# Last expert of a mixture block in quarters and column halves, the end shared by three engines, overflow tables behind the slot lists

## The chip, the cores and the metric

One core of a Trainium2 chip runs the kernel. The metric is the device time in microseconds. A timed comparison takes the median of several runs; the profile shows one execution, with the span from its first to its last instruction. TensorE is called PE here, VectorE DVE, ScalarE ACT, GpSimd POOL, and SyncE SP.

## The reference, cut to what matters

256 tokens of width 2048 go through one layer: normalise, one input projection, sliding-window attention beside a diagonal state-space mixer, output projection, then a mixture of 32 experts (the top group of four, in it the top two of eight experts per token), and a last norm. All is fp32. What the change touches is the mixture and the last norm:

```python
def hierarchical_moe(h, w_router_group, b_router_group, w_router_expert, b_router_expert,
                     w_gate, w_up, w_down):
    ...
    for g in range(N_EXPERT_GROUPS):
        gate = jnp.einsum('td,edf->tef', t, w_gate[g])
        up = jnp.einsum('td,edf->tef', t, w_up[g])
        wgt = (expert_w * group_mask[:, g:g + 1])[..., None]
        hid = (jax.nn.silu(gate) * up).astype(f32) * wgt
        out = out + jnp.einsum('tef,efd->td', hid.astype(t.dtype), w_down[g],
                               preferred_element_type=f32)
    ...
    x = x + hierarchical_moe(rmsnorm(x, g_norm_ffn), ...)
    return rmsnorm(x, g_final)
```

An expert has gate and up of 2048 x 512 and down of 512 x 2048, 12.58 MB in fp32; the 32 of them are 403 MB.

## The kernel before, in words

The program is written by hand for each engine, with semaphores; the order in the text of an engine's block is its order of execution.

**Routing.** Each (token, chosen expert) pair gets a slot in a list sorted by expert. PE counts the pairs per expert (lines 1543 to 1547), DVE turns counts into slots, PE gathers the tokens into `h_sorted` with one-hot matrices (`gather`, L1555). Ahead of and behind the counting stand dummy matmuls (`keep_busy`, L1538, six and three) on an unused bank. An expert works on a window of 64 slots (`CAP`). Experts with more than 64 pairs have overflow blocks, which would run behind expert 31; the tables for them (`nx_i`, `xexp_i`, `xcol_i`, `xbase_i`, lines 1167 to 1195) are always made. The profiled execution shows 32 blocks, so there was no overflow.

**Scales.** `scales(m)` on PE (L1560) makes, with 4 matmuls each for m = 0 to 3, the factors of each row; m = 0 is for the experts' first windows, the others for overflow. One DVE copy (L1159) takes all of them to `row_scales` and raises `scales_out`, for which ACT waits before silu. `slot_row` (L1197), which the one-hot `place` matrices need, is copied from four other matmuls (L1648); it raises `routed`, for which PE waits before the first `down`, and POOL before it copies expert windows into `hs`.

**An expert on PE.** `gate_and_up`: two halves of 8 chunks, for each chunk a gate matmul (L1592) to partitions 0 to 63 and an up matmul (L1593) to 64 to 127 of PSUM bank 0. Then silu on ACT (L743), the product on DVE (`gate`, L1204), four transposes (`turn`, L1606), a copy on ACT (L747), and `down` (L1615): 16 matmuls into banks 2 and 3. Each fp32 matmul shows as two records. ACT copies the result to `y_hi` (L750), DVE makes the rest `y_lo` (L1219), and `combine` (L1627 and L1628) spreads the rows to the tokens: for each half b of the tokens four banks (4 to 7), which DVE adds to `x1` (`add_rows`, L1211). The combine of expert e - 1 stands in expert e: half b = 0 between gate and up and `turn`, b = 1 behind `turn`.

**Weights.** Six ring slots of 2 MB; an expert's six pieces are GATE_A, UP_A, GATE_B, UP_B (8 chunks each), DOWN_A, DOWN_B (two row chunks each of down, all 2048 columns). SP issues every load in order (`refill`, L388), each behind the semaphore `consumed`, which PE raises once per piece. GATE_A and UP_A of an expert are loaded one expert ahead of the other four. Rows of a load are 16 KB long.

**The end.** Behind the last expert come its combine and adds, b = 0 and then b = 1. ACT squares each added part (L772) with a sum; behind four of them DVE makes the mean (L1239, L1240), ACT the root (L774), DVE the reciprocal (L1242) and two multiplies of 1024 columns (L1247), each followed by a store of 0.5 MB that SP issues (L430).

## Time and profile before

| | before |
|---|---|
| median of 3 timed runs | 1363.61 us (1362.33, 1363.61, 1374.37) |
| profiled execution | 1374.26 us |
| its span | 1372.6 us |
| PE busy | 1234.4 us, 90% of the span |
| DVE, ACT, POOL busy | 35%, 20%, 5% |
| moved by DMA | 454.26 MB, 331 GB/s over the span |
| mean granted PE clock | 0.949 of 2.4 GHz |

In the page's 40 slices of 34.3 us the DMA engines are between 0.1 and 0.9 busy in the first 14, and at 0.9 or more, with 428 or 429 GB/s, from there to the last but one. A granted clock of 1.00 is 2.4 GHz, 0.50 is 1.2 GHz. A busy PE means that matmuls are in flight, not that they run at full speed.

### The profile page before, as it was taken

The numbers are of one execution on the slowest core, as the hardware profiler recorded it, in microseconds if no ns is written. First come the engines' busy times: TensorE is split into PE (matmuls) and PEld (weight loads), VectorE is DVE, ScalarE is ACT, GpSimd is POOL, SyncE is SP. The second block draws the span as 40 slices with busy tenths as digits, with TensorE's granted clock in tenths as the row PEclk, the third lists the DMA queues.
The fourth block names the chain that finished last, engine by engine and source line by source line (L and its number), as shares of the span: only waits on it lengthen the run. The fifth ranks groups of instructions, "written<-read, shape, count | busy, mean of one in ns | idle before, by whom it ended". The sixth has DMA issues, their size and how long they took to land.

```text
span 1372.6 us, 15482 instructions
## 1 busy us (share of the span) xinstructions
PE 1234.4 (90%) x5850; PEld 652.5 (48%) x5850; DVE 481.3 (35%) x831; ACT 269.0 (20%) x487; POOL 69.7 (5%) x77
## 2 busy tenths in 40 slices
PE   6999988689998999989988998889898989899886
PEld 6889967578875333333333333333333333333332
DVE  6892623345653222322222322222332222332225
ACT  4664353443423000000000000000000000000002
POOL 3320000000000000000000000000000000000000
PEclk9988999899999999999999999999999999999997
DMA  8230922147366899999999999999999999999992
GB/s 283 96 107 4 181 82 103 62 162 264 141 291 276 364 429 428 429 428 428 428 429 428 429 429 428 429 428 429 429 428 428 429 428 429 429 428 429 428 429 109
DMA packets 62969, 454.26 MB, mean 331 GB/s; under 512 B 5563, under 2 KB 26332, under 8 KB 37724
## 3 DMA queue, kind: packets, MB, share of 16 engines
q1 hardware_dynamic: 61788, 452.88, 80.7%
q10 hardware_dynamic: 1152, 0.98, 0.2%
q8 instruction: 20, 0.33, 0.1%
q14 instruction: 9, 0.07, 0.0%
HBM read 451.35 MB, written 2.49 MB: 331 GB/s over the span
## 4 chain that ended last, share of the span: by engine, by line
PE 45%; DMA 43%; DVE 8%; issue 2%; ACT 1%; SPq 1%; DVEq 0%; ACTq 0%
DMA ring_mem<-in_w_up 42%; PE psum L1592 18%; PE psum L1285 4%; PE psum L1437 3%; PE psum L1480 2%; PE psum L1615 2%; PE psum L1482 2%; PE psum L1481 2%; PE psum L1593 1%; PE psum L1555 1%; SPq L388 1%; PE psum L1353 1%; PE psum L1351 1%; ACT ring_mem L610 1%; PE psum L1352 1%
## 5 line engine op out<-in xcount | busy, mean ns | idle before, releaser
L1592 PE MATMUL psum<-ring_mem,arena 128*64 128x512 f32 x1008 | 462.2, 613 | 62.0 <-DMA ring_mem<-in_w_up 62.0
L1593 PE MATMUL psum<-ring_mem,arena 128*64 128x512 f32 x1008 | 463.3, 615 | 0.0
L1592 PEld LDWEIGHTS psum<-ring_mem,arena 128*64 128x64 f32 x1008 | 138.8, 141 | 357.4 <-issue 357.3
L1615 PE MATMUL psum<-ring_mem,arena 128*64 128x512 f32 x1024 | 238.8, 621 | 0.5 <-issue 0.5
L1204 DVE SCALAR_TENSOR_TENSOR arena<-psum,arena 64x512 f32<-64x512 f32 x32 | 24.2, 757 | 484.8 <-ACT arena L743 484.6
L1211 DVE TENSOR_TENSOR arena<-psum,arena 128x512 f32<-128x512 f32 x256 | 156.0, 682 | 1.9 <-PE psum L1628 0.9
L1615 PEld LDWEIGHTS psum<-ring_mem,arena 128*64 128x64 f32 x1024 | 73.7, 143 | 150.3 <-issue 150.3
L1593 PEld LDWEIGHTS psum<-ring_mem,arena 128*64 128x64 f32 x1008 | 138.8, 141 | 0.0
L743 ACT ACTIVATE arena<-psum,arena 64x512 f32<-64x512 f32 x32 | 21.9, 684 | 484.8 <-PE psum L1593 484.8
L1219 DVE TENSOR_TENSOR y_lo<-psum,y_hi 128x512 fp32r<-128x512 f32 x64 | 41.2, 686 | 186.1 <-ACT y_hi L750 186.1
L1285 PE MATMUL psum<-arena,ring_mem 128*128 128x256 f32 x448 | 103.2, 391 | 0.0
L1627 PE MATMUL psum<-y_hi,place_part 64*128 64x512 f32 x256 | 93.3, 476 | 2.4 <-DVE y_lo L1219 2.1
L750 ACT CAST y_hi<-psum 128x512 fp32r<-128x512 f32 x64 | 34.4, 589 | 304.3 <-PE psum L1615 304.3
L1285 PEld LDWEIGHTS psum<-arena,ring_mem 128*128 128x128 f32 x448 | 87.6, 198 | 13.0 <-issue 0.7
L1628 PE MATMUL psum<-y_lo,place_part 64*128 64x512 f32 x256 | 77.8, 400 | 0.0
L493 POOL COPY arena<-arena 128x1024 f32 x31 | 32.7, 1055 | 884.3 <-PE psum L1593 835.5
L1627 PEld LDWEIGHTS psum<-y_hi,place_part 64*128 64x128 f32 x256 | 36.1, 185 | 63.8 <-DVE arena L1211 34.0
L1480 PE MATMUL psum<-w_parts,parts 128*128 128x512 f32 x128 | 51.8, 405 | 0.0
L1482 PE MATMUL psum<-w_parts,parts 128*128 128x512 f32 x128 | 50.0, 391 | 0.0
L1481 PE MATMUL psum<-w_parts,parts 128*128 128x512 f32 x128 | 49.8, 389 | 0.0
L1606 PE MATMUL psum<-ident,arena 128*128 128x128 f32 x128 | 24.3, 313 | 23.7 <-DVE arena L1204 23.7
L1015 DVE TENSOR_TENSOR w_parts<-ring_mem,w_parts 128x2048 fp32r<-128x2048 f32 x16 | 36.0, 2289 | 20.6 <-ACT w_parts L670 20.6
(323 smaller groups left out, 1053.3 us busy)
## 6 DMA issues: line engine op xcount, KB each, us to landing
ring_mem<-in_w_down SPq DMA_DIRECT2D x64, 2048.0 KB, 18.2
ring_mem<-in_w_gate SPq DMA_DIRECT2D x63, 2048.0 KB, 16.1
ring_mem<-in_w_up SPq DMA_DIRECT2D x63, 2048.0 KB, 20.5
ring_mem<-in_w_in SPq DMA_DIRECT2D x8, 2048.0 KB, 9.3
ring_mem<-in_w_out SPq DMA_DIRECT2D x8, 2048.0 KB, 8.5
arena<-in_x SPq DMA_DIRECT2D x4, 1024.0 KB, 6.0
ring_mem<-in_w_glu SPq DMA_DIRECT2D x2, 2048.0 KB, 7.6
ring_mem<-in_w_in SPq DMA_DIRECT2D x2, 1024.0 KB, 12.5
```

The source lines that it names most:

```text
L1211: TT(xs, psum[:, 4 + n, :], xs, ALU.add).then_inc(summed, 1)
L1219: TT(y_lo[:, h, :], psum[:, 2 + h, :], y_hi[:, h, :], ALU.subtract).then_inc(y_lo_ready, 1)
L1285: last = mm(psum[:, proj_bank(n), T * m:T * m + T], w[:, k, P * m:P * m + P], hT[:, k, :], start=(k == 0), stop=(k == DC - 1))
L1437: last = mm(psum[:, 0, T * (c % 2):T * (c % 2) + T], w[:, k, P * (c % 4):P * (c % 4) + P], ssm[:, k, :], start=(k == 0), stop=(k == 7))
L1480: mm(o, mix_hi[:, c0 + c, t], hi[:, c, :], start=(c == 0), stop=False)
L1481: mm(o, mix_hi[:, c0 + c, t], lo[:, c, :], start=False, stop=False)
L1482: last = mm(o, mix_lo[:, c0 + c, t], hi[:, c, :], start=False, stop=(c == 7))
L1592: g = mm(psum[0:64, 0, :], rows[:, 8 * half + c, :], wg[:, c, :], start=st, stop=sp_)
L1593: u = mm(psum[64:128, 0, :], rows[:, 8 * half + c, :], wu[:, c, :], start=st, stop=sp_)
L1615: last = mm(psum[64 * (n % 2):64 * (n % 2) + 64, 2 + n // 2, :], hid[:, 2 * half + c, :], w[:, c, 512 * n:512 * n + 512], start=(half == 0 ...
L1627: mm(psum[:, 4 + n, :], place[ps, P * b:P * b + P], y_hi[ps, n // 2, :], start=True, stop=False)
L1628: mm(psum[:, 4 + n, :], place[ps, P * b:P * b + P], y_lo[ps, n // 2, :], start=False, stop=True).then_inc(comb_mm, 1)
```

## The change

**Expert 31 in quarters.** Its gate and up come in four loads each of 4 chunks (1 MB, rows of 8 KB), one gate and one up quarter sharing a slot, and its down in two column halves of 1024 (2 MB, rows of 4 KB). `last_expert` on PE works a quarter at a time, and puts `combine(30, 0)` between quarter 2 and quarter 3, three of the four parts of `combine(30, 1)` before `turn`, and one behind it. Its down does all chunks of one column half, then of the other.

**End.** The last expert's combine runs by column half, then token half, with banks 4 to 7, 0, 1, 4, 5; DVE adds in that order and ACT squares in that order, behind a dummy Sqrt that loads the table. The multiply by the norm is split: POOL multiplies columns 0 to 1023 of `x1` by `g_fin`, ACT scales them; DVE does columns 1024 to 2047 at once with both factors.

**Tables.** `scales(0)` alone stays in the middle of expert 0's gate and up; the other three stand behind `turn(0)`. On DVE the wait for the scale matmuls and the copy of `row_scales` stand behind the table chain, next to the slot lists, and the copy is in two parts; the second one now raises `routed`.

**Dummy matmuls.** 4 and 2 in place of 6 and 3.

```diff
             for k in range(GATE_B, RING):
-                refill(NE - 1, NE - 1, k)
+                refill(LAST - 1, LAST - 1, k)
+            for q in range(4):
+                sp.wait_ge(consumed, NPRE + RING * (LAST - 1) + q + 1)
+                for m, name in enumerate(("w_gate", "w_up")):
+                    dst = ring[ring_of(q)][:, 2048 * m:2048 * m + 2048].rearrange("p (c n) -> p c n", c=4)
+                    sp.dma_start(dst, a[name].rearrange("e (p c) f -> e p c f", p=P)[LAST, :, 4 * q:4 * q + 4, :]).then_inc(landed[ring_of(q)], 16)
+            for h in range(2):
+                sp.wait_ge(consumed, NPRE + RING * (LAST - 1) + DOWN_A + h + 1)
+                sp.dma_start(slot3(ring_of(DOWN_A + h), 4), a["w_down"].rearrange("e (p c) d -> e p c d", p=P)[LAST, :, :, 1024 * h:1024 * h + 1024]
+                             ).then_inc(landed[ring_of(DOWN_A + h)], 16)
...
+            pool.wait_ge(gfin_in, 16)
+            for b in range(TB):
+                pool.wait_ge(summed, 8 * nx + (8 * NE + 2 * b + 2))
+                pool.tensor_tensor(result[:, b, 0:1024], x1[:, b, 0:1024], g_fin[:, 0:1024], ALU.mult).then_inc(gained, 1)
...
+            for b in range(TB):
+                sc.wait_ge(fin_rstd, b + 1)
+                sc.wait_ge(gained, b + 1)
+                nc_s.activation(result[:, b, 0:1024], result[:, b, 0:1024], ACT.Copy, scale=stat[:, 30 + b:31 + b]).then_inc(fin_first, 1)
...
-            v.wait_ge(scales_mm, 1)
-            nv.tensor_copy(row_scales[:, :, :], psum[:, 2, 0:2 * NE * XM].rearrange("p (m n) -> p m n", n=2 * NE)).then_inc(scales_out, 1)
...
+            v.wait_ge(scales_mm, 1)
+            nv.tensor_copy(row_scales[:, 0, :], psum[:, 2, 0:2 * NE]).then_inc(scales_out, 1)
             v.wait_ge(slots_mm, 1)
-            nv.tensor_copy(slot_row[:, :, :], psum[:, 3, :].rearrange("p (k t) -> p k t", k=2)).then_inc(routed, 1)
-            v.wait_ge(routed, 1)
+            link(nv.tensor_copy(slot_row[:, :, :], psum[:, 3, :].rearrange("p (k t) -> p k t", k=2)))
...
+            v.wait_ge(scales_out, 1)
             gate(0, row_scales[64:128, 0, NE:NE + 1])
+            v.wait_ge(scales_mm, 2)
+            nv.tensor_copy(row_scales[:, 1:XM, :], psum[:, 2, 2 * NE:2 * NE * XM].rearrange("p (m n) -> p m n", n=2 * NE)).then_inc(routed, 1)
+            v.wait_ge(routed, 1)
...
-            keep_busy(6)
+            keep_busy(4)
...
-            keep_busy(3)
+            keep_busy(2)
...
+            def last_expert():
+                pe.wait_ge(hs_ready, LAST)
+                for q in range(4):
+                    w = weights(LAST, q, 16).rearrange("p (m c n) -> p m c n", m=2, c=4)
+                    for c in range(4):
+                        st, sp_ = q == c == 0, q == c == 3
+                        mm(psum[0:64, 0, :], hs[:, 4 * q + c, :], w[:, 0, c, :], start=st, stop=sp_)
+                        last = mm(psum[64:128, 0, :], hs[:, 4 * q + c, :], w[:, 1, c, :], start=st, stop=sp_)
+                    last.then_inc(consumed, 1)
+                    if q == 2:
+                        pe.wait_ge(summed, 8 * LAST)
+                        combine(LAST - 1, 0)
+                combine(LAST - 1, 1, range(3))
+                turn(LAST)
+                combine(LAST - 1, 1, range(3, 4))
+                pe.wait_ge(hid_ready, NE)
...
-            for m in range(XM):
-                last = scales(m)
-            last.then_inc(scales_mm, 1)
+            scales(0).then_inc(scales_mm, 1)
...
+            pe.wait_ge(scales_out, 1)
             turn(0)
+            for m in range(1, XM):
+                last = scales(m)
+            last.then_inc(scales_mm, 1)
             pe.wait_ge(routed, 1)
             down(0)
```

On DVE, before the change, the end of the routing work, the copy of all row scales (256 columns) and the first table operations follow each other:

```order
L1155 TENSOR_TENSOR ssm_params<-arena,stat 128x4x32
L1157 TENSOR_TENSOR ssm_params<-arena 128x4x32
L1159 COPY arena<-psum 128x256
L1161 CAST itab<-ssm_params 128x32
L1164 TENSOR_SCALAR ssm_params<-ident,ssm_params 128x128 x4
L1167 TENSOR_SCALAR arena<-arena 128x32
```

and the table chain ends directly ahead of the copy of the slot rows (512 columns), the product of expert 0 (64x512) and its two place operations:

```order
L1194 TENSOR_SCALAR arena<-ssm_params,arena 128x32
L1195 TENSOR_SCALAR arena<-arena 128x8
L1197 COPY arena<-psum 128x512
L1204 SCALAR_TENSOR_TENSOR arena<-psum,arena 64x512
L1214 TENSOR_SCALAR arena<-arena 128x256
L1216 SCALAR_TENSOR_TENSOR place_part<-arena 128x256
L1219 TENSOR_TENSOR y_lo<-psum,y_hi 128x512 x2
```

In the change the table operations follow the routing work with no copy between them:

```order
L1184 TENSOR_TENSOR ssm_params<-arena,stat 128x4x32
L1186 TENSOR_TENSOR ssm_params<-arena 128x4x32
L1188 CAST itab<-ssm_params 128x32
L1191 TENSOR_SCALAR ssm_params<-ident,ssm_params 128x128 x4
L1194 TENSOR_SCALAR arena<-arena 128x32
```

and the copies of the row scales stand at the other end of the chain, 64 columns ahead of the slot rows and 192 behind expert 0's product:

```order
L1220 CAST itab<-arena 128x8
L1221 TENSOR_SCALAR arena<-ssm_params,arena 128x32
L1222 TENSOR_SCALAR arena<-arena 128x8
L1224 COPY arena<-psum 128x64
L1226 COPY arena<-psum 128x512
L1232 SCALAR_TENSOR_TENSOR arena<-psum,arena 64x512
L1252 COPY arena<-psum 128x192
L1241 TENSOR_SCALAR arena<-arena 128x256
L1243 SCALAR_TENSOR_TENSOR place_part<-arena 128x256
```

The chain has moved ahead of the wait for PE's scale matmuls, and a second wait for them now stands between the product and the place operations.

On PE, before the change, expert 0 ends its gate and up, the slot matmuls (128x128), the transposes of `turn(0)` (ident) and `down(0)` follow:

```order
L1592 MATMUL psum<-ring_mem,arena 64x512
L1593 MATMUL psum<-ring_mem,arena 64x512
L1648 MATMUL psum<-ssm_params,ones 128x128 x4
L1606 MATMUL psum<-ident,arena 128x128 x4
L1615 MATMUL psum<-ring_mem,arena 64x512 x16
```

In the change 12 of the 16 scale matmuls stand between `turn(0)` and `down(0)`:

```order
L1633 MATMUL psum<-ring_mem,arena 64x512
L1710 MATMUL psum<-ssm_params,ones 128x128 x4
L1646 MATMUL psum<-ident,arena 128x128 x4
L1600 MATMUL psum<-ssm_params,rank_onehot 128x64 x12
L1655 MATMUL psum<-ring_mem,arena 64x512 x16
```

They have left the middle of the gate and up, where 4 remain.

On PE, in the change, the gate and up matmuls of expert 31's last quarter (L1676, L1677) are followed by three parts of expert 30's second combine half, of which the third stands first here, then the transposes, the fourth part, and the down matmuls by column halves (L1690):

```order
L1667 MATMUL psum<-y_hi,place_part 128x512
L1668 MATMUL psum<-y_lo,place_part 128x512
L1646 MATMUL psum<-ident,arena 128x128 x4
L1667 MATMUL psum<-y_hi,place_part 128x512
L1668 MATMUL psum<-y_lo,place_part 128x512
L1690 MATMUL psum<-ring_mem,arena 64x512 x16
```

Before, expert 31 was a pass of the loop, with one combine half between gate and up and `turn` and one whole half behind `turn`.

## Rows read from the trace of the kernel before

**Rows 1.** The page, part 4: shares of the chain by engine.
```profile
PE 45%; DMA 43%; DVE 8%; issue 2%; ACT 1%; SPq 1%; DVEq 0%; ACTq 0%
```

**Rows 2.** Busy time by stretch; the columns are in its first line.
```profile
core 0: us, PE busy (x) PEld busy (x) DVE busy (x) ACT busy (x) POOL busy (x), PEclk, DMA share, GB/s
300.00:310.00 10.00, 10.00 (x59) 8.73 (x58) 5.76 (x6) 2.68 (x3) 1.28 (x5) 1.00 0.98 385
396.00:399.00 3.00, 3.00 (x4) 1.16 (x4) 2.66 (x12) 0.59 (x1) 0.52 (x1) 0.50 1.03 431
444.00:450.00 6.00, 4.80 (x14) 2.10 (x16) 1.47 (x3) 0.37 (x1) 1.13 (x1) 0.50 1.00 427
466.00:470.00 4.00, 4.00 (x24) 1.62 (x20) 0.00 (x0) 0.63 (x1) 0.52 (x1) 1.00 0.10 41
540.00:1290.00 750.00, 675.82 (x2964) 255.20 (x2962) 196.11 (x333) 54.31 (x102) 27.37 (x26) 0.96 1.01 429
1342.00:1344.00 2.00, 2.00 (x13) 0.87 (x10) 0.00 (x0) 0.61 (x1) 0.00 (x0) 1.00 0.08 33
1366.00:1368.00 2.00, 0.00 (x0) 0.00 (x0) 1.66 (x5) 0.20 (x1) 0.00 (x0) 0.50 1.00 408
```

**Rows 3.** Timeline 388 to 475 us: start, us, engine, line, operation; waits in brackets.
```profile
395.77 7.09 PE L1538 MATMUL psum<-arena,ident 128*128 128x512 f32 x12
...
401.45 0.23 DVE L1124 TENSOR_TENSOR arena<-arena 128x64 f32<-128x64 f32 x1
...
402.70 0.30 PE L1543 MATMUL psum<-arena,ones 128*128 128x32 f32 x2
...
406.98 15.50 PE L1555 MATMUL psum<-sel_part,x_parts 128*128 128x512 f32 x64 [0.42 <-DVE sel_part L1139]
```

**Rows 4.** Timeline 429 to 450 us, expert 0 and the tables.
```profile
429.42 3.79 PE L1560 MATMUL psum<-ssm_params,rank_onehot 128*128 128x64 f32 x32
...
433.25 0.42 DVE L1159 COPY arena<-psum 128x256 f32<-128x256 f32 x1 [21.21 <-PE psum L1560]
...
440.36 1.28 ACT L743 ACT_TABLE_LOAD   x1 [17.16 <-PE psum L1593]
...
442.77 0.23 DVE L1195 TENSOR_SCALAR arena<-arena 128x8 f32<-128x8 f32 x1
...
443.87 0.76 DVE L1204 SCALAR_TENSOR_TENSOR arena<-psum,arena 64x512 f32<-64x512 f32 x1
...
444.69 1.12 PE L1606 MATMUL psum<-ident,arena 128*128 128x128 f32 x4 [3.37 <-DVE arena L1204]
```

**Rows 5.** Chain of waits 380 to 545 us: start, us, what (down of expert 0).
```profile
446.32 9.14 PE psum L1615 x32
```

**Rows 6.** Timeline from expert 30's down to the end.
```profile
1317.15 7.09 PE L1615 MATMUL psum<-ring_mem,arena 128*64 128x512 f32 x32
...
1334.46 1.02 PE L1592 MATMUL psum<-ring_mem,arena 128*64 128x512 f32 x1 [2.70 <-DMA ring_mem<-in_w_up]
...
1343.39 0.68 ACT L743 ACTIVATE arena<-psum,arena 64x512 f32<-64x512 f32 x1 [18.03 <-PE psum L1593]
...
1348.20 7.09 PE L1615 MATMUL psum<-ring_mem,arena 128*64 128x512 f32 x32
...
1355.34 1.07 ACT L750 CAST y_hi<-psum 128x512 fp32r<-128x512 f32 x2 [9.15 <-PE psum L1615]
1355.95 1.29 DVE L1219 TENSOR_TENSOR y_lo<-psum,y_hi 128x512 fp32r<-128x512 f32 x2 [5.29 <-ACT y_hi L750]
...
1358.14 4.87 DVE L1211 TENSOR_TENSOR arena<-psum,arena 128x512 f32<-128x512 f32 x8 [0.90 <-PE psum L1628]
...
1365.05 4.73 SPq L430 DMA_DIRECT2D out_block<-ring_mem  x4
...
1366.93 2.48 DVE L1247 SCALAR_TENSOR_TENSOR ring_mem<-arena,stat 128x1024 f32<-128x1024 f32 x2
```

**Rows 7.** Single lines: count, duration min/median/max in ns, form.
```profile
L474 POOL TENSOR_TENSOR wr<-wr,g_rt x1: 1153/1153/1153, 103.2 to 103.2; 128x576 f32<-128x576 f32 x1
...
L731 ACT CAST x_parts<-arena x4: 1028/1035/1041, 356.4 to 394.3; 128x1024 fp32r<-128x1024 f32 x4
```

More of the change, by code:

```diff
@@ L313, in hymba_block @@
         FIRST, FIRST_SIDE = 0, 1
+        LAST = NE - 1
+        LAST_ROWS = [(h, b, g) for h in range(2) for b in range(TB) for g in range(2)]
+        LAST_BANKS = (4, 5, 6, 7, 0, 1, 4, 5)
         ring_of = lambda k: (PRE + k) % RING
@@ L756, in _ @@
             scale_at = row_scales.rearrange("p m n -> p (m n)")
-            with sc.Fori(1, NE) as e:
+            with sc.Fori(1, LAST) as e:
                 silu(e, scale_at[0:64, bass.ds(e, 1)])
                 hidden_and_rows(e)
+            silu(LAST, scale_at[0:64, LAST:LAST + 1])
+            sc.wait_ge(hidT_mm, NE)
+            nc_s.copy(hid[:, :, :], psum[:, 1, :].rearrange("p (m t) -> p m t", m=4)[:, :, P - CAP:P]).then_inc(hid_ready, 1)
+            for h in range(2):
+                sc.wait_ge(consumed, RING * LAST + (NPRE + DOWN_A + h + 1))
+                nc_s.copy(y_hi[:, h, :], psum[:, 2 + h, :]).then_inc(y_hi_ready, 1)
             sc.wait_ge(routed, 1)
@@ L1580, in weights, with gate_and_up_half @@
                 pre = 16 * len([m for m in range(NPRE) if m % PRE == ring_of(k)]) if ring_of(k) < PRE else 0
-                pe.wait_ge(landed[ring_of(k)], 16 * block_no + pre if ahead and block_no is not FIRST else 16 * block_no + (pre + 16))
+                pe.wait_ge(landed[ring_of(k)], 16 * block_no + (pre + more) if ahead and block_no is not FIRST else 16 * block_no + (pre + 16 + more))
                 return ring[ring_of(k)]
-            def gate_and_up_half(block_no, half, rows):
+            def gate_and_up_half(block_no, half, rows, more=0):
                 kg, ku = ((GATE_A, UP_A), (GATE_B, UP_B))[half]
-                wg = weights(block_no, kg).rearrange("p (c n) -> p c n", c=8)
-                wu = weights(block_no, ku).rearrange("p (c n) -> p c n", c=8)
+                wg = weights(block_no, kg, more).rearrange("p (c n) -> p c n", c=8)
+                wu = weights(block_no, ku, more).rearrange("p (c n) -> p c n", c=8)
                 for c in range(8):
@@ L1617, in down, with combine @@
                     last.then_inc(consumed, 1)
-            def combine(block_no, b):
+            def combine(block_no, b, cols=range(4)):
                 if b == 0:
@@ L1622, in combine @@
                     pe.wait_ge(place_ready, block_no + 1)
-                for n in range(4):
+                for n in cols:
                     if b == 1:
@@ L1659, in _ @@
                 with pe.Fori(0, nx) as j:
-                    expert(j + NE)
-            pe.wait_ge(summed, 8 * nx + 8 * NE)
-            for b in range(TB):
-                combine(nx + (NE - 1), b)
+                    expert(j + NE, 16)
+            pe.wait_ge(place_ready, nx + NE)
+            for i, (h, b, g) in enumerate(LAST_ROWS):
+                if i in (0, 4):
+                    pe.wait_ge(y_lo_ready, 2 * nx + (2 * NE - 1 + h))
+                if i == 0:
+                    pe.wait_ge(summed, 8 * nx + 8 * NE)
+                if i >= 6:
+                    pe.wait_ge(summed, 8 * nx + (8 * NE + i - 5))
+                ps = slice(64 * g, 64 * g + 64)
+                o = psum[:, LAST_BANKS[i], :]
+                mm(o, place[ps, P * b:P * b + P], y_hi[ps, h, :], start=True, stop=False)
+                mm(o, place[ps, P * b:P * b + P], y_lo[ps, h, :], start=False, stop=True).then_inc(comb_mm, 1)
 def t5_onehot():
```

88 lines of the change are left out of this document (53 added, 35 removed).

## The prediction

> **What bounds the kernel now.** I read the chain of waits first. By engine it is shared by PE and DMA, with DVE a distant third [rows 1]. The busy time by stretch says which of the two it is where: from 540 to 1290 us the DMA engines are busy 1.01 of the time and move 429 GB/s [rows 2]. An expert is 12.58 MB, so 29.3 us at that rate, and nothing that PE does in there changes the time. The end of the weight stream is fixed by when the DMA engines became permanently busy and by the bytes behind that. From 466 to 470 they are busy 0.10 of the time [rows 2], 0.4 us at its start: the last pause, 3.6 us or more, in which SP waits for PE to give back the slots of expert 1. So what the change can give lies in two places: PE earlier ahead of 470 (all loads, and the end, move with it), and the stretch behind the last load. Traffic has stopped by 1342 to 1344 (0.08 busy [rows 2]), but the span ends at 1372.6: some 30 us with no weight moving.
>
> **Front, the dummy matmuls.** Before the counting matmuls PE runs six fp32 ones, 395.77 to 402.86; the one-hot rows were ready when the DVE's L1124 ended, 401.68, and counting starts at 402.70 [rows 3]. A sixth part at full clock is some 0.9 us, so two fewer free PE before the rows are ready, and counting starts at about 401.75: 0.95 us earlier. The later cut (three to two) stands before a gather that waits for DVE; it gives nothing. Its cover was PE work, and PE now idles about 1.3 instead of 0.4 us there.
>
> **Front, the tables.** DVE today sits 21.21 us until the scale matmuls are done (433.25 [rows 4]), and only then runs the table chain, whose last operation starts at 442.77. That is 9.4 us behind 433.6, while PE is through at 441.3 and waits 3.37 us for gate(0) [rows 4]. In the change the wait stands behind the chain, so the chain runs in the 21.2 us idle: cost nothing, with 11 us to spare. If that cover were gone, it would cost the 3.4 us it costs now. The 16 scale matmuls take 3.79 us [rows 4]; 12 of them, 2.8 us, move from the middle of expert 0's gate and up to behind its turn. The new chain, with the 0.95 us in: second half ends at 440.2 - 2.8 - 0.95 = 436.4; table load and silu, which today run from 440.36 to 442.34, end at 438.5; gate(0) 0.77 and turn 0.75 to 1.12 bring 440.3; the 12 scale matmuls 443.1; a DVE copy of 192 columns (at most the 0.42 of L1159) and two hand-overs 443.6. There `routed` lets PE into down(0), which starts at 446.32 today [rows 5]. **Gain 2.7 us**, and it passes whole into the DMA stream, since the pause at 466 is longer than that. Both ends of this term come from the clock. Today it falls in the idle ahead of turn(0) and stands at 0.50 from 444 to 450 [rows 2], so down(0) takes 9.14 us [rows 5] where the same 16 matmuls take 7.09 elsewhere (1348.20 [rows 6]). Now PE idles only 1.9 us, but short and narrow work follows. If the clock never falls, add 2.1 (4.8 in all). If it falls before the 12 scale matmuls, these take up to twice 2.8, and the gain is about zero. I take the middle: it falls again, but behind them, as the first three us of such matmuls at 430 ran undisturbed.
>
> **End, the last gate and up.** The last UP load lands at 1334.46, after PE has waited 2.70 us [rows 6]. PE then does a whole half, 16 fp32 matmuls, the first part at half clock, till 1343.3; silu starts 1343.39 [rows 6]. At full clock 16 take 7.09 us (0.44 each), so a quarter of eight takes 3.5. The loads are in the same order with the same bytes, released by the same counts, so quarter q lands where slot q landed: the last at 1334.46, those ahead 4.9 us apart (2.10 MB at 429 GB/s): 1329.6, 1324.7, 1319.8. PE leaves down(30) at 1324.24 (1317.15 + 7.09 [rows 6]): quarter 0 to 1327.8, 1 to 1331.3, 2 to 1334.8, half of the neighbour's combine 1.2 to 1336.0, quarter 3 to 1339.5. Never idle, so never at half clock: silu 3.8 us earlier, at 1339.6. Silu to the end of turn keeps its 2.4 us: 1342.0. Three of the other four combine groups run during silu and gate instead of behind turn, one (0.45) beside the 0.37 us copy of the hidden rows. Down starts at 1342.45, not 1348.20: 5.75 us earlier. The first down slot lands by 1339.4 (3 us of cover), the second by 1344 for a need at 1346.
>
> **End, down and combine.** Column halves let the copy and the difference of half 0 (half of the 1.07 and 1.29 [rows 6]) hide behind 3.5 us of matmuls. Behind the end at 1349.55 stand one copy 0.6, one difference 0.7 and 0.3 for DVE's register load: the eight adds, 4.87 us as now [rows 6], run 1351.2 to 1356.1, before 1358.14 to 1363.0. Gain 6.9. PE keeps two banks ahead of them; ACT's Sqrt table, 1.28 us like the load at 440.36 [rows 4], hides in the same place.
>
> **End, norm and store.** The eighth square ends at about 1357.0 (0.84 behind its add), the mean and root take 0.6, and at 1357.6 DVE and ACT start on a block at once: DVE 1.24 for 1024 columns (half of 2.48 [rows 6]), ACT 1.04 (the nearest row, a cast of that size [rows 7]). GpSimd must have multiplied x1 by g before that: 576 columns took it 1.153 us [rows 7], so by estimate 2.05 for 1024; block 0 runs 1352.5 to 1354.6, block 1 to 1356.6, needed at 1357.6 and 1359.1. Hidden, with 3 and 2.5 us of cover. The first store goes out at 1358.75, before 1365.05 [rows 6]. Here the bound changes: today the four stores are spread by the multiplies, the last one issued at about 1369.4 behind the multiplies that began at 1366.93 [rows 6]. Now they come within 1.6 us, 2.10 MB at the 408 GB/s of the output window [rows 2] is 5.1 us, and it sets the end: 1358.75 + 0.85 until data moves + 5.1 + 0.9 from the last data to the end = 1365.6. **Gain 7.0 us**; with no such bound it would be 8.8, and if the stores start a microsecond late, 6.
>
> **The sum.** 2.7 + 7.0 = 9.7. The profiled execution had 1374.26 us (span 1372.6), so it would be 1364.6. The median of the three timed runs is 1363.61, at which they lie with one at 1374.37: the profiled one is at their upper end. I take the same 9.7 off the median: 1353.9 us, 0.71% less.
>
> **A rule against it.** Eight 1 MB loads and two of 4 KB rows replace 2 MB loads of 16 KB rows. The nearest rows: the 0.5 MB stores, queued, still moved 408 GB/s, and the window 300 to 310, with loads of 2 KB rows in it, gave 385 at 0.98 busy [rows 2]. At 385 the last quarter would land 2.2 us late (8.4 MB), of which 1.5 are covered by PE's backlog: +0.7 to +1 us. I take zero and keep one us for the range. The Trainium skill (DMA: Bandwidth & Descriptors, section Measured) says a transfer should be 1 MiB or more to reach 75% of the peak; at 75% of 429 GB/s, 8.4 MB would take 6.5 us longer, and the gain would shrink by 5 us. The rows of the queued stores speak against it.
>
> **Rivals.**
> (A) The clock stays full ahead of down(0): the front gives 4.8, the whole 11.8: 1351.8. For: PE's idle is 1.9 us instead of 3.4. Against: the work around it is narrow, and behind the narrow router matmuls the clock stood at 0.50 from 396 to 399 although PE was busy 3.00 of 3.00 [rows 2].
> (B) It falls early, the scale matmuls run at half rate: the front gives about zero, 1356.6.
> (C) The missing dummy matmul costs the clock in the gather, which is 15.50 us at full clock [rows 3]. A fall like that at 396 would cost 1.5 to 3 us: about 1356.
> (D) Slower small loads: 0.7 to 1 us by the row at 385 GB/s, and 2.7 if PE's new wait brings the half clock back, which costs 8.8 - 7.09 = 1.7 us at the last gate and up today: 1354.6 to 1356.6. By the skill's 75% (DMA: Bandwidth & Descriptors, section Measured) it would be 1358.9.
> (E) Slower than before: (C) in full. If the half clock held through the whole gather, its 64 matmuls would take 0.43 us (half rate) instead of 0.24, 27.3 instead of 15.5: +11.8, a net 2.1 us slower, 1365.7. It decides from 9.7 us lost, some 23 us at half clock; every fall in this trace was over within 7 us of dense work, so it is unlikely.
> (F) The parts don't do what they say: DVE's chain waits for something else, PE's quarters for late landings, and only the end in halves works: 4 to 6 us, 1358 to 1360.
>
> **Chances.** Forecast 0.53 (own range 1352.5 to 1355.5), A 0.12, B 0.10, C 0.07, D 0.08, E 0.02, F 0.05, and 0.03 for a gain beyond A. The range reaches from 1349.5 (A, with stores at 429 GB/s and spread of the timing) to 1359.5 (D and F). A measurement of this kernel can tell about 1% from no change, 13.6 us. A gain over that needs A and more, or the spread of the runs before (12 us) to fall that way: 0.18. Within 1%: 0.78. Slower by over 1%: 0.04.
>
> **What would show it.** DVE's table operations right behind its L1157 work near 412, gate(0) at about 438.6, down(0) at about 443.6; the clock of 436 to 450 decides between A, B and the forecast, that of 402 to 412 shows C. The DMA pause at 466 ends 2.7 us earlier and is some 1.8 us shorter, and the whole steady stretch is shifted by 2.7. In the end no PE wait for a load longer than 0.5 us from 1322 on, half clock nowhere in the last gate and up, down starting 5.75 us earlier relative to the last landing, adds without a gap, and the four stores back to back. The prediction is wrong if PE waits for a quarter, if GpSimd's multiplies are over 4 us, or if the first store isn't about 24 us behind the last quarter's landing.

## The result, and the profile after

| | before | after |
|---|---|---|
| median of 20 runs each | 1374.2 us (1360.96 to 1376.05) | 1359.05 us (1354.71 to 1367.39) |
| ratio after / before | | 0.9936, 95% interval 0.9907 to 0.9965 |
| profiled execution | 1374.26 us, span 1372.6 | 1358.0 us, span 1356.0 |
| mean granted clock | 0.949 | 0.957 |

The ratio, 0.9936, is that of the means of the 20 runs (1361.39 and 1370.17 us): the changed kernel is faster by 0.64%, 0.35 to 0.93%: less than 1%, but more than its measurement is uncertain. Both kernels' times fall in two groups some 11 us apart (before: 8 runs up to 1364.5 and 12 from 1373.65; after: 11 up to 1360.06 and 9 from 1366.22). Within a group the change gives 6.9 us (medians 1363.46 and 1356.58) and 7.4 us (1374.5 and 1367.1). So the two medians of the table, 15 us apart, mostly say how many runs fell in which group, and so do the two spans, 16.6 us apart. Even the 8.8 us between the means hold some 1.6 of this (0.15 of the runs times 11 us). The share is not a property of the kernel: when before was timed again beside the runs below, 23 of 74 were in its upper group.

The page of after, part 4, shares of the chain by engine, is nearly that of [rows 1]:

```profile
PE 45%; DMA 42%; DVE 8%; ACT 2%; issue 2%; SPq 1%; DVEq 0%; ACTq 0%
```

**Where 9.5 of the 16.6 us are.** Busy time by stretch from 92 to 115 us, first of before, then of after (us, PE, PEld, DVE, ACT, POOL busy, granted clock, DMA share, GB/s). The program is the same up to there:

```profile
92.00:115.00 23.00, 22.05 (x105) 21.33 (x106) 8.42 (x8) 12.16 (x16) 9.61 (x9) 0.58 0.27 88
```
```profile
92.00:115.00 23.00, 21.62 (x165) 20.80 (x164) 8.83 (x9) 19.40 (x28) 9.63 (x9) 1.00 0.28 90
```

Before ran there at a mean clock of 0.58, after at 1.00. Both had waited 1.4 us for DVE and then begun the 48 narrow matmuls (64 columns, 96 records) of the first `ssm_output`. Timeline of before, PE, start and duration first:

```profile
92.95 0.43 PE L1351 MATMUL psum<-arena,ring_mem 128*128 128x64 f32 x2 [1.37 <-DVE arena L924]
...
95.23 0.39 PE L1352 MATMUL psum<-arena,ring_mem 128*128 128x64 f32 x2
95.45 0.58 PE L1353 MATMUL psum<-arena 128*128 128x64 f32 x2
95.83 0.64 PE L1351 MATMUL psum<-arena,ring_mem 128*128 128x64 f32 x2
```

From 95.5 a pair takes 0.64 us instead of 0.39, with no gap between matmuls. The one-hot rows, which L1124 finished from 401.45 in before [rows 3], come from 391.95 in after:

```profile
391.95 0.23 DVE L1153 TENSOR_TENSOR arena<-arena 128x64 f32<-128x64 f32 x1
```

That is 9.50 us earlier in code that nobody touched.

**Front.** Timeline of after, 396 to 446 us, answering to [rows 3 to 5]:

```profile
396.60 15.47 PE L1595 MATMUL psum<-sel_part,x_parts 128*128 128x512 f32 x64 [1.27 <-DVE sel_part L1168]
```
```profile
430.26 0.84 PE L1646 MATMUL psum<-ident,arena 128*128 128x128 f32 x4 [2.03 <-DVE arena L1232]
430.89 5.22 PE L1600 MATMUL psum<-ssm_params,rank_onehot 128*128 128x64 f32 x24
436.56 9.24 PE L1655 MATMUL psum<-ring_mem,arena 128*64 128x512 f32 x32 [0.45 <-DVE arena L1252]
```
```profile
410.78 0.23 DVE L1222 TENSOR_SCALAR arena<-arena 128x8 f32<-128x8 f32 x1
420.23 0.22 DVE L1224 COPY arena<-psum 128x64 f32<-128x64 f32 x1 [9.22 <-PE psum L1600]
```

From the one-hot rows to the gather's start 4.65 us (396.60 - 391.95), before 5.53: 0.88 less. The table chain ends at 411.0 and DVE then has 9.22 us to spare. But from the gather to down(0) it is 39.96 us, before 39.34. The 12 scale matmuls, 24 records, take 5.2 us and down(0) still 9.24. Busy time of after by stretch:

```profile
427.00:430.00 3.00, 1.23 (x10) 0.97 (x8) 1.33 (x2) 1.96 (x2) 0.00 (x0) 1.00 1.02 437
431.00:437.00 6.00, 5.55 (x27) 5.22 (x28) 0.78 (x3) 0.37 (x1) 0.00 (x0) 0.50 1.01 434
437.00:441.00 4.00, 4.00 (x12) 1.06 (x10) 0.42 (x1) 0.00 (x0) 1.04 (x1) 0.51 0.98 418
441.00:446.00 5.00, 5.00 (x26) 1.60 (x24) 0.00 (x0) 0.14 (x1) 0.00 (x0) 1.00 0.94 336
457.00:460.00 3.00, 3.00 (x16) 1.05 (x14) 0.00 (x0) 0.26 (x1) 0.14 (x1) 1.00 0.10 41
540.00:1290.00 750.00, 675.96 (x2962) 255.15 (x2962) 199.27 (x338) 54.65 (x103) 26.70 (x26) 0.96 1.01 428
1319.00:1333.00 14.00, 13.55 (x68) 5.19 (x64) 4.95 (x8) 1.05 (x2) 0.00 (x0) 1.00 1.02 412
```

The clock is at half (1.2 GHz) from 431 to 441, exactly where the scale matmuls now stand. The last DMA pause is still there (457 to 460, 0.10 busy), and the steady stretch moves 428 GB/s.

**End.** GATE_B of expert 2, the first load behind the pause, goes out in before, and then in after, at (timeline of SP):

```profile
469.36 0.35 SPq L388 DMA_DIRECT2D ring_mem<-in_w_gate  x1
```
```profile
459.73 0.35 SPq L392 DMA_DIRECT2D ring_mem<-in_w_gate  x1
```

I measure the rest of the span from there: 903.24 before, 896.27 after, 6.97 us less. The timeline of after, answering to [rows 6]:

```profile
1329.79 0.68 ACT L760 ACTIVATE arena<-psum,arena 64x512 f32<-64x512 f32 x1 [13.94 <-PE psum L1677]
...
1332.65 7.09 PE L1690 MATMUL psum<-ring_mem,arena 128*64 128x512 f32 x32
...
1341.63 4.87 DVE L1275 TENSOR_TENSOR arena<-psum,arena 128x512 f32<-128x512 f32 x8 [0.54 <-issue]
...
1343.01 4.67 POOL L524 TENSOR_TENSOR ring_mem<-arena 128x1024 f32<-128x1024 f32 x2 [39.02 <-DVE arena L1275]
...
1349.05 2.92 SPq L442 DMA_DIRECT2D out_block<-ring_mem  x4
```

Counted from GATE_B(2), the last down starts 5.92 us earlier, the adds 6.88, the first store 6.37, the end 6.97. So nearly the whole gain is there when the adds begin. The three parts add up: 9.50 (not the change) + 0.13 (front, 0.88 less 0.75 by GATE_B(2)) + 6.97 (end) = 16.6 us, the difference of the spans.

### The profile page after: what moved, and what is told of

Its sections match the earlier page's. It is cut to its first block, busy times and chain, and to the rows that moved or that the text cites. A ratio compares the mean times of both kernels' runs of the same rounds, so it can differ in the third digit from the quotient of the medians.

```text
span 1356.0 us, 15431 instructions
## 1 busy us (share of the span) xinstructions
PE 1220.9 (90%) x5844; PEld 641.8 (47%) x5844; DVE 479.1 (35%) x830; ACT 271.3 (20%) x490; POOL 74.3 (5%) x79
## 4 chain that ended last, share of the span: by engine, by line
PE 45%; DMA 42%; DVE 8%; ACT 2%; issue 2%; SPq 1%; DVEq 0%; ACTq 0%
DMA ring_mem<-in_w_up 41%; PE psum L1632 18%; PE psum L1325 4%; PE psum L1477 3%; PE psum L1520 2%; PE psum L1655 2%; PE psum L1522 2%; PE psum L1521 2%; PE psum L1633 1%; PE psum L1595 1%; PE psum L1676 1%; SPq L392 1%; ACT ring_mem L627 1%; PE psum L1417 1%; PE psum L1391 1%
## 5 line engine op out<-in xcount | busy, mean ns | idle before, releaser
L1632 PE MATMUL psum<-ring_mem,arena 128*64 128x512 f32 x976 | 446.4, 613 | 59.1 <-DMA ring_mem<-in_w_up 59.1
L1633 PE MATMUL psum<-ring_mem,arena 128*64 128x512 f32 x976 | 447.4, 614 | 0.0
L1632 PEld LDWEIGHTS psum<-ring_mem,arena 128*64 128x64 f32 x976 | 134.4, 141 | 344.4 <-issue 344.3
L1655 PE MATMUL psum<-ring_mem,arena 128*64 128x512 f32 x992 | 232.1, 623 | 0.5 <-DVE arena L1252 0.5
L1238 DVE TENSOR_TENSOR arena<-psum,arena 128x512 f32<-128x512 f32 x248 | 151.2, 681 | 10.0 <-PE psum L1668 9.0
L1655 PEld LDWEIGHTS psum<-ring_mem,arena 128*64 128x64 f32 x992 | 71.3, 144 | 146.0 <-issue 145.4
L1633 PEld LDWEIGHTS psum<-ring_mem,arena 128*64 128x64 f32 x976 | 134.6, 141 | 0.0
L1667 PE MATMUL psum<-y_hi,place_part 64*128 64x512 f32 x248 | 89.2, 471 | 0.0
L1668 PE MATMUL psum<-y_lo,place_part 64*128 64x512 f32 x248 | 73.9, 395 | 0.0
```

Source lines behind the costliest of these rows:

```text
L1238: TT(xs, psum[:, 4 + n, :], xs, ALU.add).then_inc(summed, 1)
L1632: g = mm(psum[0:64, 0, :], rows[:, 8 * half + c, :], wg[:, c, :], start=st, stop=sp_)
L1633: u = mm(psum[64:128, 0, :], rows[:, 8 * half + c, :], wu[:, c, :], start=st, stop=sp_)
L1655: last = mm(psum[64 * (n % 2):64 * (n % 2) + 64, 2 + n // 2, :], hid[:, 2 * half + c, :], w[:, c, 512 * n:512 * n + 512], start=(half == 0 ...
L1667: mm(psum[:, 4 + n, :], place[ps, P * b:P * b + P], y_hi[ps, n // 2, :], start=True, stop=False)
L1668: mm(psum[:, 4 + n, :], place[ps, P * b:P * b + P], y_lo[ps, n // 2, :], start=False, stop=True).then_inc(comb_mm, 1)
```

## The experiments

Theory: the front's gain was eaten by the half clock, which begins with PE's idle ahead of turn(0); the end gives all of it. In runs 1 to 3 the two groups of times are still there, and "low group" is the one under 1361 us. "Rest" is the time from GATE_B(2)'s issue to the end of the span. Before's own lower group had its median at 1363.8 us beside runs 1 to 4, 1364.8 beside 5 to 8 and 1365.0 beside 9 to 11, so between medians of different sets about 1 us says nothing; there the stages of the traces decide.

**1. Dummies ahead of turn(0)** (label e1_busy_before_turn).

```diff
+            for _ in range(2):
+                mm(psum[:, 4, :], ident[:, :], x1[:, 0, 0:512], start=True, stop=True)
             pe.wait_ge(scales_out, 1)
             turn(0)
```

> The changed kernel with two dummy fp32 matmuls of 512 columns (bank 4) in PE's idle between the slot matmuls and turn(0), which is 2.03 us there; they fill some 1.7 of it. Theory T (the 12 scale matmuls behind turn(0) are slow because PE's idle takes the clock away): the clock stays at 1.00 from 431 to 441 (counted in the changed kernel's own times), the scale matmuls take 2.8 instead of 5.03 us and down(0) 7.1 instead of 9.24; from the gather's start to down(0)'s start 37.7 instead of 39.96 us; the whole 4.4 us shorter. Rival U (narrow work alone takes the clock away, idle or not): the clock still falls, 39.9 us and no difference in time. Rival V (the place behind turn costs it whatever the clock): scale matmuls faster or not, the start of down(0) stays within 0.5 us because DVE's copy is what is waited for.

Median of the low group 1354.6 us (10 of 12 runs), against 1356.6 for after and 1356.2 for run 4, timed beside it. Timeline of PE:

```profile
428.47 0.72 PE L1646 MATMUL psum<-ident,arena 128*128 128x128 f32 x4 [0.32 <-DVE arena L1232]
429.02 2.79 PE L1600 MATMUL psum<-ssm_params,rank_onehot 128*128 128x64 f32 x24
432.26 7.09 PE L1655 MATMUL psum<-ring_mem,arena 128*64 128x512 f32 x32 [0.45 <-DVE arena L1252]
```

Gather (394.78) to down(0) is 37.48 instead of 39.96 us. Useless work of 1.9 us makes the scales 2.4 us and down 2.15 us shorter: the idle took the clock, not the narrow work by itself (U falls) nor the place (V falls). Only 1.6 to 2.0 of the 4.4 us reach the end, though. The trace shows where the others went. Counted from the gather, GATE_B(2) goes out 4.64 us sooner than in after (58.49 for 63.13) and the weight traffic stops 4.6 sooner (at about 932.4 for 937.0), so the stream passed all of it on. But in expert 30 the half clock comes back twice:

```profile
1289.17 1.05 PE L1632 MATMUL psum<-ring_mem,arena 128*64 128x512 f32 x1 [2.71 <-DMA ring_mem<-in_w_up]
...
1302.91 8.74 PE L1655 MATMUL psum<-ring_mem,arena 128*64 128x512 f32 x32
```

From 1289 to 1292, behind the wait for a load, the granted clock is 0.53, from 1303 to 1307, in the down, 0.59. The down of expert 30 starts 2.91 us sooner than in after, takes 8.74 instead of 7.09, and the last down starts 1.25, the span ends 1.28 sooner.

**2. All scale matmuls in the middle** (label e2_scales_middle).

```diff
-            scales(0).then_inc(scales_mm, 1)
+            for m in range(XM):
+                last = scales(m)
+            last.then_inc(scales_mm, 2)
...
             turn(0)
-            for m in range(1, XM):
-                last = scales(m)
-            last.then_inc(scales_mm, 1)
```

> The changed kernel with all 16 scale matmuls again in the middle of expert 0's gate and up (DVE's two copies stay where the change puts them). Theory T: the second half ends 2.8 us later, so silu, gate(0) and turn(0) are 2.8 us later (turn at 433.1 instead of 430.3 in the changed kernel's times), the scale matmuls run at full clock in the middle, and down(0) starts directly behind the copy of the hidden rows, at some 434.4 instead of 436.56: 37.8 us after the gather's start instead of 39.96. Down(0) is still slow (about 9.2), as PE idles 2 us and more before turn(0). The whole is some 2.1 us shorter. Rival V (moving the scales is what gives, at any clock): down(0) starts later than in the changed kernel, by up to 0.6 us.

```profile
442.09 0.72 PE L1646 MATMUL psum<-ident,arena 128*128 128x128 f32 x4 [2.03 <-DVE arena L1232]
443.32 8.73 PE L1655 MATMUL psum<-ring_mem,arena 128*64 128x512 f32 x32 [0.51 <-issue]
```

Gather (405.75) to down(0) is 37.57 us, 37.8 expected: with the scales undone the kernel reaches down(0) 2.4 us sooner than with them moved. Down pays for the half clock alone. The 2 us that I expected of the whole didn't come, and not for noise: the low group is at 1356.5 (8 of 12 runs), and in the trace GATE_B(2) goes out 2.93 us sooner behind the gather than in after (60.20 for 63.13), but the span ends 0.15 later (959.55 for 959.40). Here too the clock is at half in expert 30 (0.57 over 1303 to 1307), behind a wait of 2.70 us for a load. (The profiled execution is one of the upper group, with a clock of 0.57 over 92 to 115 us as well.)

**3. The overflow scales ahead of turn(0)** (label e3_scales_in_gap).

```diff
-            turn(0)
             for m in range(1, XM):
                 last = scales(m)
             last.then_inc(scales_mm, 1)
+            turn(0)
```

> The changed kernel with the 12 overflow scale matmuls ahead of turn(0), in PE's idle behind the slot matmuls, instead of behind it. Theory T: PE has real work where it idled 2.03 us, the clock stays up, the 12 take 2.8 us (to about 431.1 in the changed kernel's times), turn(0) starts 0.8 us later than now and the overflow copy of DVE is done beside it; down(0) starts at about 432.4 instead of 436.56 (35.8 us after the gather's start instead of 39.96) and takes 7.1 instead of 9.24 us: 6.3 us shorter in all. Rival U (narrow work takes the clock away even without an idle): the 12 take up to 5 us, down(0) starts at about 434.6 and takes 9.2: 2 us shorter. Rival W (the DMA stream, not PE, sets the rest): stages move but the end doesn't.

```profile
427.93 2.79 PE L1600 MATMUL psum<-ssm_params,rank_onehot 128*128 128x64 f32 x24
430.56 0.68 PE L1646 MATMUL psum<-ident,arena 128*128 128x128 f32 x4
431.75 7.09 PE L1655 MATMUL psum<-ring_mem,arena 128*64 128x512 f32 x32 [0.51 <-issue]
```

Gather (396.44) to down(0) 35.31 us: 4.65 us less, and down 2.15 less, 6.8 in all, a little more than expected of the stage. The end moved by less: low group 1353.6 (only 4 of 12 runs, so the median of all, 1362.56, says little), 3.0 below after instead of the 6.3 expected. Run 7 takes that up.

**4. Dummies at 92 us** (label e4_busy_at_92).

```diff
             ssm_transposes(1, 1)
+            for _ in range(4):
+                mm(psum[:, 7, 0:T], ident[:, :], hT[:, 0, :], start=True, stop=True)
             ssm_output(0)
```

> The changed kernel with four dummy matmuls (256 columns, fp32, bank 7) ahead of the first ssm_output (L1391 to L1393), in PE's wait of 1.38 us for DVE at 92 us. It has nothing to do with the change; it tests why runs of one kernel lie 9 to 11 us apart. Theory X: in some runs the clock falls in or behind that wait and stays at half for some 20 us of narrow matmuls, which costs 9.4 us. Then all runs of this kernel lie within 2 us of each other at about 1355 to 1357, with no group near 1367, and its profile has the clock at 1.00 from 93 to 115. Rival Y (the clock falls in these narrow matmuls whatever comes before, or elsewhere): the runs still fall in two groups about 9 to 11 us apart.

All 10 runs lie between 1355.08 and 1357.8, median 1356.22. Without PE's 1.4 us of idle there is no upper group. From here on every kernel has this edit; the end's runs are compared with 1356.22 and, by stage, with this run's rest, 896.26.

**5. The kernel before with the same dummies** (label e5_before_busy_at_92).

> The kernel before with the same four dummy matmuls at 92 us. Theory X (the fall at 94 us is the whole of the distance between the two groups of run times): all runs within 2 us of 1363.5, no group near 1375. Set beside the changed kernel with the same edit (median 1356.2) this gives the change's own worth: 7.3 us or 0.54%. Rival: the kernel before still shows two groups, then the groups have another cause as well.

All 12 runs lie between 1362.13 and 1367.36, median 1364.89; the upper group is gone here too, though the spread is 5.2 us, not 2. The change is then worth 8.7 us (0.64%), 1.4 more than expected; 1.0 of it can be the two sets, though run 8, which was timed with this one and differs from run 4 only in the last norm, is 8.8 below it. The profiled execution shows where more can come from:

```profile
1324.22 1.05 PE L1594 MATMUL psum<-ring_mem,arena 128*64 128x512 f32 x1 [2.60 <-DMA ring_mem<-in_w_up]
...
1337.95 8.74 PE L1617 MATMUL psum<-ring_mem,arena 128*64 128x512 f32 x32
```

Its last down starts 878.85 us behind GATE_B(2), before's 878.84, but takes 8.74 instead of 7.09: in the form of before the half clock can return in the last down, in some executions. So the change is worth some 7 us, or 8.7 where that happens; how often it does isn't known.

**6. Front undone** (label e6_front_undone): all edits of the front taken back, the end kept. Part of the edit:

```diff
...
-            keep_busy(4)
+            keep_busy(6)
...
+            for m in range(XM):
+                last = scales(m)
+            last.then_inc(scales_mm, 1)
...
             turn(0)
-            for m in range(1, XM):
-                last = scales(m)
-            last.then_inc(scales_mm, 1)
-            pe.wait_ge(routed, 1)
```

> The changed kernel with the dummy matmuls at 92 us and the whole front as it was before (six and three dummies around the counting, all scale matmuls in the middle with one copy, table chain behind the copy); only the end is changed. Theory T (the front gives nothing net, as its 2.8 us went into scale matmuls at half clock; all of the gain is the end): the same as the changed kernel with that edit, 1356.2 +- 0.5, and from the issue of GATE_B(2) to the end 896.3. Rival (the front gave its 2.7 and the end only 4.5): 1358.9.

1355.62 us (1354.65 to 1357.55), rest 896.2. The whole front is worth nothing that the times can tell; the end is the gain.

**7. Both cures** (label e7_scales_in_gap_busy_at_92): runs 3 and 4 together.

> The overflow scale matmuls ahead of turn(0), and the dummy matmuls at 92 us: the two cures together. In the changed kernel with the second cure the DMA engines' last pause, just before GATE_B(2) is issued, is about 3 us (0.04 to 0.18 busy for three us). With the first cure down(0) is 4.6 us nearer to the gather and 2.2 us shorter, but no more than the pause can reach the end. Theory W' (DMA stream is the cap): 3 us less than 1356.2, so 1353.2, no pause left. Theory T without a cap: 1349.6.

1352.51 us (1350.65 to 1354.6, 6 runs), 3.7 less than 1356.22, and 0.9884 (0.9844 to 0.9925) of before: the fastest of the study. Busy time around the pause, of run 4 and then of run 7:

```profile
453.00:457.00 4.00, 4.00 (x22) 1.36 (x20) 0.00 (x0) 0.15 (x1) 0.03 (x1) 1.00 0.27 107
```
```profile
453.00:457.00 4.00, 4.00 (x18) 1.58 (x19) 3.96 (x8) 0.00 (x0) 0.00 (x0) 1.00 0.98 416
```

The pause is gone. GATE_B(2) goes out 6.86 us sooner behind the gather (56.28 for 63.14), but the rest is 2.6 us longer (898.9 for 896.26), so 4.2 us reach the end of this execution, 3.7 by the medians. W' is right in kind, but its 3 us were too few: the weight traffic stops 5.7 us sooner behind the gather (at about 931.2 for 936.9), more than the pause in the row above is long. The down of expert 30 starts 5.33 us sooner, and then loses 1.1 to the half clock, as in run 1 (7.09 in run 4):

```profile
1299.28 8.18 PE L1657 MATMUL psum<-ring_mem,arena 128*64 128x512 f32 x32
```

The last down starts 4.24 us sooner. In run 3 the same down takes 8.26 us.

**8. The last norm on DVE alone** (label e8_norm_on_dve). GpSimd's products are taken out too.

```diff
...
-                nc_s.activation(result[:, b, 0:1024], result[:, b, 0:1024], ACT.Copy, scale=stat[:, 30 + b:31 + b]).then_inc(fin_first, 1)
...
-                STT(result[:, b, 1024:D], x1[:, b, 1024:D], stat[:, 30 + b:31 + b], g_fin[:, 1024:D], ALU.mult, ALU.mult).then_inc(fin_ready, 1)
+                for cols, done in ((slice(0, 1024), fin_first), (slice(1024, D), fin_ready)):
+                    STT(result[:, b, cols], x1[:, b, cols], stat[:, 30 + b:31 + b], g_fin[:, cols], ALU.mult, ALU.mult).then_inc(done, 1)
```

> The changed kernel with the dummies at 92 us and the last norm on DVE alone (four scaled products of 1024 columns, 1.28 us each, no product on GpSimd and none on ScalarE). Theory S (the four stores, 0.5 MB each, bound the end: 6.95 us from the first store's issue to the span's end): DVE gives out a half block each 1.28 us, about as fast as a store moves (0.52 MB at 408 GB/s is 1.29 us), so only 0.2 to 0.4 us are lost: 1356.5. Rival (sharing among three engines is what gives the end its gain): DVE's 2.5 us of extra work all appear at the end: 1358.7.

```profile
1348.57 4.12 SPq L442 DMA_DIRECT2D out_block<-ring_mem  x4
```

The four issues take 4.12 instead of 2.92 us, and nothing changes: 1356.1 us, rest 896.27, 6.93 from the first store to the end (after: 6.95). The four stores of 0.52 MB bound this stage; sharing it by three engines brings nothing. Before, where the issues were spread over 4.73 us [rows 6], it was 7.55.

**9. Quarters undone** (label e9_quarters_undone). The loads are reordered to match, and that part of the edit isn't shown.

```diff
...
-                        mm(psum[0:64, 0, :], hs[:, 4 * q + c, :], w[:, 0, c, :], start=st, stop=sp_)
-                        last = mm(psum[64:128, 0, :], hs[:, 4 * q + c, :], w[:, 1, c, :], start=st, stop=sp_)
...
+                for half in range(2):
+                    gate_and_up_half(LAST, half, hs, 16)
+                    if half == 0:
+                        pe.wait_ge(summed, 8 * LAST)
+                        combine(LAST - 1, 0)
```

> The changed kernel with the dummies at 92 us; the last expert's gate and up in two halves instead of four quarters (the same eight loads of 1 MB in the same slots, but a slot holds one half of gate or of up, as before), the combine of expert 30's first rows between the halves. Theory Q (the quarters save half of the work behind the last landing): PE does 16 instead of 8 pairs behind the last landing, so silu is later by 3.5 us (7.09 - 3.5), or 5.3 if PE's wait for the last load brings the half clock back: 1359.7 to 1361.5. Rival (PE, not the landing, sets it, since in the changed kernel PE never waits there): all matmuls are the same in number, and nothing is lost: 1356.2.

1359.37 us, +3.15; rest 899.08, +2.8. The rival is out: PE waits for the load again, though the clock stays at 1.00 behind it (1324 to 1333 us), so the half clock's share of Theory Q did not come:

```profile
1324.74 0.61 PE L1635 MATMUL psum<-ring_mem,arena 128*64 128x512 f32 x1 [1.77 <-DMA ring_mem<-in_w_up]
```

It is less than 3.5 because in the changed kernel the last quarter starts 0.6 us behind the landing (866.4 us behind GATE_B(2), here 865.7).

**10. Last down by row chunks** (label e10_down_by_rows). The two loads of down are by row chunks again too, which isn't shown.

```diff
...
-                sc.wait_ge(consumed, RING * LAST + (NPRE + DOWN_A + h + 1))
+                sc.wait_ge(consumed, RING * LAST + (NPRE + DOWN_B + 1))
...
-                for h in range(2):
-                    w = weights(LAST, DOWN_A + h).rearrange("p (c n) -> p c n", c=4)
+                down(LAST)
```

> The changed kernel with the dummies at 92 us; the last down by row chunks over all columns, as before, instead of column halves. Theory C (the halves hide one copy and one difference behind matmuls): from down's end to the first add there are two copies (1.07) and two differences (1.29) one behind the other in part, as in the steady experts, instead of one each: the first add is 1.0 to 1.3 us later and the end with it: 1357.4. Rival (the combine and the adds have slack): under 0.3 us.

1356.99 us. From the end of down to the first add 2.38 us, 1.89 in after; rest 896.53, +0.3. Smaller than the 1.0 to 1.3 that I gave. Before, this piece took 2.85 us (1355.29 to 1358.14 [rows 6]); by my reading the final combine's new order (half 0 first) saves the other half, as it needs only the first difference, but no run undoes that order.

**11. The neighbour's combine behind the last gate and up** (label e11_combine_behind).

```diff
...
-                    if q == 2:
-                        pe.wait_ge(summed, 8 * LAST)
-                        combine(LAST - 1, 0)
-                combine(LAST - 1, 1, range(3))
-                turn(LAST)
-                combine(LAST - 1, 1, range(3, 4))
+                pe.wait_ge(summed, 8 * LAST)
+                combine(LAST - 1, 0)
+                turn(LAST)
+                combine(LAST - 1, 1)
```

> The changed kernel with the dummies at 92 us; the neighbour's combine (expert 30) stands again behind the last gate and up (first rows) and behind the turn (second rows), with DVE's gate ahead of the adds, as in the other experts. By my sum for the change: three groups of 0.45 us return to the path between turn and down, and half a combine of 1.2 us leaves the matmuls ahead of the last quarter, where PE is 1 us behind the landing: down starts 1.35 us later than now minus up to 1.2 us: 0.15 to 1.35 us, 1356.4 to 1357.6. Rival (the half combine ahead of the last quarter costs its 1.2 us, so moving it gave nothing): no difference or a little faster.

1357.53 us, +1.3; rest 897.53, +1.26, the upper end of what I gave.

## Why the prediction was right or wrong

**The end: right in its sum.** 7.0 predicted, 6.97 measured in the two profiled executions. Down earlier by 5.92 (5.75), adds by 6.88 (6.9), first store by 6.37 (6.3), first store to the end 6.95 (6.85). PE never waited for a quarter (clock 1.00, busy 13.55 of 14 us from 1319 to 1333). Runs 9 to 11 take the parts away one at a time: quarters 2.8, combine 1.26, column halves 0.3 to 0.5. That is 4.4 to 4.6 of the 6.97. The rest no run isolates; in the traces the largest piece is the half clock in before's last gate and up (some 8.8 for 7.09 us), which didn't come back in run 9. Run 8 shows that the sharing by three engines, which I took for a step of the path, has no part in it: the stores were my bound and they alone set it. GpSimd's product took 2.33 us per 1024 columns, not the 2.05 that I scaled from [rows 7]; the two together took 4.67, over the 4 us that I had named as a sign of being wrong, and still stayed hidden, so that sign was badly chosen. The Trainium skill (GPSIMD Engine Reference, Elementwise — side-by-side cycle accounting) has 4497 ns for an fp32 tensor_tensor of 2048 elements, half of which is 2.25, by estimate; the trace agrees.

**The front: wrong, 2.7 predicted, 0.13 measured.** The dummies gave 0.88 of their 0.95 us, and the chain of tables was hidden with 9 us to spare (I had said 11). The failing step is "I take the middle: it falls again, but behind them, as the first three us of such matmuls at 430 ran undisturbed". Those matmuls at 430 had 22 us of work without a gap ahead of them (the gather, from 406.98, and half a gate and up); the moved ones stand behind 2.03 us of idle. They ran at half rate, 5.2 for 2.8 us, which is rival B (front about zero). In all six profiled executions with the scales behind turn(0) and no dummies ahead of it (after, runs 4 and 8 to 11) the group took 5.22 us, so this is no matter of chance; I gave it 0.10. The term had two halves. Turn(0) did come earlier, 33.66 us behind the gather for 37.71 [rows 3, 4]: 4.05 gained. But from turn(0) to down(0) it is 6.30 us for 1.63: 4.67 lost, where run 1 at full clock needs 3.79. With run 1's number the term is 0.88 + 4.05 - 2.16 = 2.77, so the sum up to down(0) was right but for the clock. Runs 1 and 3 show both the cause and a cure.

A second step of the term failed: it "passes whole into the DMA stream, since the pause at 466 is longer than that", and so to the end. In run 1 the stream did pass on 4.6 of 4.64 us, but the end of the profiled execution got 1.3, as the half clock in expert 30 took the rest; in run 2 it got nothing of 2.93. So even at full clock the front would have brought the end less than 2.7: by run 1 some 1.4 in the profiled execution (1.28 and the 0.13), 1.7 to 2.1 by the medians. I had no term for what an earlier stream does to PE's waits and its clock in the last experts, and why the clock falls there in runs 1, 3 and 7 and not in after is open.

With 0.13 in place of 2.7 the forecast's 9.7 becomes 7.1 us, what the groups show (6.9 and 7.4).

**The base.** I took 9.7 off 1363.61, the median of three runs. Of 20 runs before, 12 were near 1375. My remark that the profiled one lies "at their upper end" was the thread to pull: 11 us between runs of one kernel have a place in the trace, and it was at 92 to 115 us, in the trace in front of me. "Every fall in this trace was over within 7 us of dense work" was false for the same stretch: PE was busy 22.05 of 23 us there, at 0.58. It happened to do no harm to the sum, but it carried my 0.02 for rival E. That the time, 1359.05, lies in my range (near its upper end) is luck: 11 of 20 runs fell in the lower group, and with 10 the median would have been near 1363.

**The measurement.** This is the third step that failed: I said that a measurement "can tell about 1% from no change, 13.6 us", and so put 0.78 on a change that can't be told from none. The change is within 1% (0.64%), but 20 runs of each tell 0.3% (the interval is 0.9907 to 0.9965), and it is plainly faster. The 12 us spread of the runs before, which I counted as uncertainty, is the distance of the two groups.

**Rivals.** A fell: the clock did not stay up. B happened. C fell: the gather took 15.47 us at full clock, with PE idle 1.27 us before it. D's slower loads were there, 412 for 429 GB/s from 1319 to 1333, and the last quarter landed about 0.6 us later (865.7 behind GATE_B(2) by run 9, before 865.10), but PE was behind it by that much and nothing was lost. E and F fell.

## What to carry to other kernels

Work moved behind a short idle of PE must be priced at half clock unless a trace shows otherwise; the better place for it is in the idle itself, where it costs nothing and keeps the clock (run 3). Where runs of one kernel fall in groups, find the place in the trace before predicting: here four dummy matmuls removed a group 11 us slower, more than the whole change is worth. And a gain ahead of a saturated stream must be followed to the end, stage by stage: it is worth at most the idle time left in the stream (5.7 of 6.86 us passed in run 7), and less where the waits behind it cost the clock (1.3 of 4.64 us in run 1).

## What the hardware showed that I had not expected

- The half clock held on through dense work. With a mean of 0.58 over the 23 us from 92, PE was at half for some 19 of them (0.42 x 23 / 0.5), busy 22.05 of 23, in matmuls without a gap (64 columns wide to 111 us, then 256), which ran at full clock in another execution.
- Idle of only 1.4 us ahead of such work was enough to make it a matter of chance (12 of 20 runs before and 23 of 74 when it was timed again, 9 of 20 after, none of the 71 in runs 4 to 11, with four dummies in it). At turn(0) 2.03 us, followed by narrow work, lost the clock in all six profiled executions; followed by the down matmuls (run 2) it lost it as well, but the dear part was shorter, 8.73 for 9.24 us. The Trainium skill (TensorE: Matmul & The Clock Gate, What's actually happening) says that the gate goes by how busy PE has been of late. The trace agrees at turn(0), and differs at 92 to 115 us, where a PE busy 0.96 of the time stood at half; there the measurement decides.
- Four stores of 0.52 MB took 6.93 to 6.95 us from first issue to the end whether they were issued within 2.92 or 4.12 us.
- At the end of the weight stream the clock can cost what was won ahead of it: the down of expert 30 took 8.74, 8.26 and 8.18 us in runs 1, 3 and 7, and 7.09 in the other ten profiled executions.
